# Sample stage of a streaming encoder step: group A first, and a part of the far selection moved into the prompt stage

## The chip, the cores and the metric

One Trainium2 chip, eight cores, each running the same program on its own share of the work. No core waits for another. A time is the device time of the slowest core in microseconds. TensorE (PE) multiplies matrices into PSUM; VectorE (DVE), ScalarE (ACT) and GpSimd (POOL) compute elementwise; SyncE (SP) issues transfers. Each engine works through its own instructions in order and waits on semaphores.

## What is computed

One layer of an encoder, for 2064 prompt tokens (16 of them learned) and, on each core, one stream of 16 new tokens with 1024 cached ones. Group A has 8 heads of sparse attention with one shared key and value head: an indexer scores every admissible key, and each query attends to its 256 best. Group B has 4 heads of differential attention, with two maps each:

```python
_, sel = lax.top_k(score, k_top)                       # group A
logits = einsum('bqhd,bqkd->bqhk', qa, k_sel) * DH_A ** -0.5
logits = logits - slopes_a * dist                      # -inf where not valid
o_a = einsum('bqhk,bqkd->bqhd', softmax(logits), v_sel)

logits = einsum('bqhcd,blhcd->bhcql', qb, kb) * DH_B ** -0.5 - slopes_b * dist
p = softmax(where(adm, logits, -inf))                  # group B, two maps
o_b = einsum('bhql,blhe->bqhe', p[:, :, 0] - lam * p[:, :, 1], vb)
```

Behind it stand an output projection, a squared-ReLU MLP and norms.

## The kernel before

Each core owns two tiles of 128 prompt queries, a near one (1040 keys) and a far one (2064 keys), and its stream. The program runs in stages, with a barrier of all engines between them: values and index scores, keys, `attend_sample`, `attend_prompt`, `feed_forward`.

**The selection.** There is no sort. For each row, 25 halvings search the threshold above which 256 scores lie: a pass over the row that counts, and two steps on one column (`halve_on_vector` or `halve_on_scalar`, L185 to L196). Then `close` (L198) turns scores into a mask in 11 steps, q = 0 to 10: q0 to q2 and q4 work on one column, q3, q5, q8, q9 and q10 are passes over all keys (L213, L217, L223, L225, L227), q6 is a scan (L219) and q7 a compare of int16 (L221). One semaphore orders them all. The stream's row is done when the sample stage begins. The near rows have their closing left, the far rows their last seven halvings (18 to 24) and their closing. The near tile of the prompt stage needs the near mask at its start; the far tile needs the far mask.

**`attend_sample`** (L1268). PSUM holds LG (three banks, logits), TP (three banks, transposes) and PV (two, products). PE: `logits(0)` of group B (L1356), heads 0 and 1 from keys already in SBUF, heads 2 and 3 when their transfers have landed; `logits(1)` of group A (L1363 to L1368), into LG too, when DVE has taken B's (`s_lx`); `apply(0)` and `apply(1)`: 9 transposes (L1380) in three groups, copied by ACT to PT (L1436), and products with the values (L1390). B's products are 512 columns wide, A's 64. `join` (L1410) sums the masked rows of OW, which DVE fills (L1481 and L1485). Then ACT takes squares of B's heads (L1444), POOL raises to a power (L1344), DVE scales (L1511), and PE and ACT turn the output into OT (L1416, L1450). ACT also runs far halvings 18 to 21 ahead of the exponentials (L1428), and 22 to 24 beside the first three copies. DVE runs the near closing around the two takes of logits (L1459, L1463) and its last step (L227) when DTn has been loaded anew; between and behind the two outputs it runs steps 0 to 4 of the far closing. SP issues the keys of heads 2 and 3, the cached values (L1325), the new values, the prompt's first queries, and, when B's logits are ready, the reload of DTn (L1329), over B's keys.

**`attend_prompt`** (L1527). 32 jobs: near tile (0 to 15), far tile (16 to 31), each with 8 heads of A and 8 maps of B. For each job PE makes logits (L1693), DVE adds the bias and takes the maximum (L1848, `take`), ACT the exponentials (L1790), PE transposes (L1713), ACT copies (L1806), PE multiplies with values (L1728), DVE scales the output (L1884). DVE's loop over g runs, in this order: for an even B map `combine(g)`, which merges its two maps (L1873) for job g+1 to transpose; `take(g + 3)`; the inverse of the sums; `finish(g - 1)`; and then step 5 + g of the far closing while one is left. In job g PE makes the logits of job g + 4, for which DVE must have taken those two units earlier. ACT's loop runs the copies of job g, with the exponentials of g + 2 among them. `take(16)`, the first of the far tile, waits for the whole far closing; it stands in loop 13.

Of the kernel before, what the change touches and what calls it, by code (L numbers as in the profile page):

```python
# [48 lines left out]
FAR_EARLY = 5  # L49
# [1218 lines left out]
def attend_sample(nc, cache_kb, cache_v, dist_early, qx, qT, QA, z_out, k_out, KA, S_all, DTn, DTf, choice, OT, keys_sent):  # L1268
# [7 lines left out]
    with ExitStack() as ctx:  # L1276
# [23 lines left out]
        JOINED = [LG[0:Q, i * 512:i * 512 + W] for i in range(2)]  # L1300

# [12 lines left out]
        FAR_BESIDE = (0, 1, 2)  # L1314
        far_late = choice.rows(2, S_all[:, FAR_AT:], DTf[:, :], None, far_junk[:, :])
        far = choice.far_end(S_all, DTn, DTf)
# [3 lines left out]
        @block.sync  # L1320
        def _(sp):
            sp.dma_start(KBs[:, :, PAST:SKEYS], k_out[NK:H_B, :, PKEYS:ROWS].rearrange("h p t -> p h t")).then_inc(s_kn, 16)
            for h in range(NK, H_B):
                sp.dma_start(KB[h][:, 0:PAST], cache_kb[:, h, :]).then_inc(s_kb[h], 16)
            sp.dma_start(VS[:, 0:NB, :], cache_v).then_inc(s_v, 16)  # L1325
            sp.dma_start(VS[0:Q, NB, :], z_out[PKEYS:ROWS, 2 * DH:ZCOLS]).then_inc(s_vn, 16)
            load_queries(sp, QA, qT, 0, 0, s_qa)
            sp.wait_ge(s_qk, 1)
            sp.dma_start(DTn[:, 0:STREAM_AT], dist_early[:, 0:STREAM_AT]).then_inc(s_dt, 16)  # L1329
            sp.wait_ge(s_qa, 64)  # L1330
            sp.wait_ge(s_dt, 16)
            for i, n in enumerate(keys_sent):
                sp.wait_ge(n, 16 * -(-(ROWS // TG * KBLK - i) // len(keys_sent)))
# [13 lines left out]
        def _(pe):  # L1347
            def logits(g):
                if g == 0:
                    for h in range(H_B):  # L1350
                        if h >= NK:
                            pe.wait_ge(s_kb[h], 16)
                        if h == NK:
                            pe.wait_ge(s_kn, 16)
                        for a, size in banks:
                            mm = pe.matmul(LG[:, a:a + size], QBs[:, h, :, :].rearrange("p m i -> p (m i)"),  # L1356
                                           KB[h][:, a:a + size], start=(h == 0), stop=(h == H_B - 1))
                else:
                    pe.wait_ge(s_lx, 1)
                    pe.wait_ge(s_dr, 2)  # L1360
                    for a, size in banks:
                        if a < PAST:
                            pe.matmul(LG[:, a:a + size], QAs[0:DH, :, :].rearrange("p h i -> p (h i)"),  # L1363
                                      KAs[:, a:a + size], start=True, stop=False)
                        else:
                            pe.matmul(LG[:, a:a + size], QAs[:, :, :].rearrange("p h i -> p (h i)"),
                                      KA[:, PKEYS:ROWS].bitcast(F32), start=True, stop=False)
                        mm = pe.matmul(LG[:, a:a + size], SPr[:, :], DAr[:, a:a + size], start=False, stop=True)  # L1368
                mm.then_inc(s_qk, 1)

            def apply(g):
                pe.wait_ge(s_ex, g + 1)

                def transposes(k):
                    n = g * NG + k
                    if n >= 3:
                        pe.wait_ge(s_pt, n - 2)
                    for j in GROUPS[k]:
                        rows = min(P, SKEYS - j * P)
                        tr = pe.transpose(TP[0:rows, n % 3, (j % 4) * P:(j % 4 + 1) * P],  # L1380
                                          X[g][:, j * P:j * P + rows], idn[:, :])
                    tr.then_inc(s_tr, 1)

                def products(k):
                    n = g * NG + k
# [9 lines left out]
                if g == 0:  # L1395
# [11 lines left out]
            pe.wait_ge(s_lx, 2)  # L1407
            for g in range(2):
                pe.wait_ge(s_out, g + 1)
                pe.matmul(JOINED[g], join[:, :], OW[g][:, :], start=True, stop=True).then_inc(s_join, 1)  # L1410
            for k, landed in ((0, s_oa), (1, s_fo)):
                pe.wait_ge(landed, 1)
                pe.wait_ge(s_pt, 2 * NG)
                for j in range(4):
                    c = 4 * k + j
                    tr = pe.transpose(TP[:, k, j * Q:(j + 1) * Q], O[:, c * P:(c + 1) * P], idn[0:Q, 0:Q])  # L1416
                tr.then_inc(s_ft, 1)

        @block.scalar
        def _(act):  # L1420
            act.activation(SPr[:, :], SP[:, :], ACT.Copy).then_inc(s_dr, 1)
            act.activation(DAr[:, :], bias, ACT.Copy).then_inc(s_dr, 1)
            lambda_exponentials(act, lv, s_lam)
            for h in range(HALVINGS - FAR_LATE, HALVINGS - len(FAR_BESIDE)):
                choice.halve_on_scalar(act, far_late, h)
            for g in range(2):
                act.wait_ge(s_nm, g + 1)
                act.activation(X[g][:, :], X[g][:, :], ACT.Exp, bias=nm[:, g:g + 1], scale=sl[:, 1 - g:2 - g],  # L1428
                               accum_out=sm[:, g:g + 1]).then_inc(s_ex, 1)
            for n in range(2 * NG):  # L1430
                blocks = GROUPS[n % NG]
# [6 lines left out]
                if n in FAR_BESIDE:  # L1438
                    choice.halve_on_scalar(act, far_late, HALVINGS - len(FAR_BESIDE) + FAR_BESIDE.index(n))
            act.wait_ge(s_join, 1)  # L1440
            for h in range(H_B):
# [4 lines left out]
            act.wait_ge(s_join, 2)  # L1446
            act.activation(O[:, 0:W], JOINED[1], ACT.Copy).then_inc(s_oa, 1)
            for k in range(2):
                act.wait_ge(s_ft, k + 1)
                act.activation(OT[:, 4 * k:4 * k + 4, 2 * P:OWN],  # L1450
                               TP[:, k, 0:4 * Q].rearrange("p (j q) -> p j q", j=4), ACT.Copy).then_inc(s_fc, 1)
# [3 lines left out]
        def _(dve):  # L1455
            def take(g):
                dve.wait_ge(s_qk, g + 1)
# [4 lines left out]
                else:  # L1462
                    dve.tensor_scalar(X[1][:, :], LG[:, 0:SKEYS], 1.0, -3.0e38, ALU.mult, ALU.max,  # L1463
                                      accum_out=mx[:, 1:2]).then_inc(s_lx, 1)
                dve.wait_ge(s_lx, g + 1)
                dve.tensor_scalar(nm[:, g:g + 1], mx[:, g:g + 1], sl[:, 3 - g:4 - g], None, ALU.mult).then_inc(s_nm, 1)

            def output(g):

                dve.wait_ge(s_ex, g + 1)  # L1470
# [4 lines left out]
                dve.wait_ge(s_ri, 2 + g)  # L1475
                dve.wait_ge(s_zero, 2)
                dve.wait_ge(s_pvg, NG * (g + 1))
# [49 lines left out]
def attend_prompt(nc, qT, QA, z_out, ident, lambdas, sub_g, KA, K, S_all, DTn, DTf, choice, w_blocks, OT):  # L1527
# [19 lines left out]
    with ExitStack() as ctx:  # L1547
# [71 lines left out]
        far = choice.far_end(S_all, DTn, DTf)  # L1619
        block = ctx.enter_context(nc.Block())  # L1620
# [160 lines left out]
        def _(act):  # L1781
# [38 lines left out]
            for g in range(NG):  # L1820
# [3 lines left out]
                take(g)  # L1824
            finish(TN - 1)
# [3 lines left out]
        def _(dve):  # L1829
# [100 lines left out]
            for g in range(NG):  # L1930
# [11 lines left out]
                if FAR_EARLY + g < CLOSE:  # L1942
                    choice.close(dve, far, FAR_EARLY + g)
# [438 lines left out]
```

## Time and profile before

| | us |
|---|---|
| three runs | 786.87, 789.4, 851.81 |
| median | 789.4 |
| the profiled execution | 788.45 |
| its span, slowest core (core 0) | 786.7 |
| spans of the other cores | 777.5 to 786.2 |
| busy on core 0: PE, DVE, ACT, POOL | 714.9, 513.2, 460.5, 125.1 |

The span goes from the first to the last instruction of a core. PE is busy for 91% of it, but that is an average over stages with different limits. The stretch of time that belongs to a stage is found by its lines: L1356 is the first of PE in the sample stage, L1693 the first in the prompt stage. Where a row has square brackets, they hold the idle time of the engine ahead of it and what ended it.

### The profile page before, as it was taken

How to read it: one execution, taken by the hardware profiler on the slowest of the kernel's cores; microseconds unless marked ns; L12 is line 12 of the kernel's file. 1: busy time of each engine (PE TensorE's matmuls, PEld its weight loads, DVE VectorE, ACT ScalarE, POOL GpSimd, SP SyncE). 2: the span in 40 equal slices, each digit the busy share in tenths (PEclk: the TensorE clock that was granted, in tenths of full speed). 3: DMA queues.
4: the chain of work that ended last, by engine and by line, in shares of the span. 5: the costliest groups of instructions: out<-in, count | busy, mean ns of one | idle time of the engine just before them, and what ended most of it. 6: DMA issues, size and time to landing. Idle time of an engine off the chain costs nothing. (4 is left out here: it accounts for less than half of the span.)

```text
span 786.7 us, 13106 instructions; the slowest of 8 cores (777.5 to 786.7 us)
## 1 busy us (share of the span) xinstructions
PE 714.9 (91%) x4849; PEld 672.4 (85%) x4849; DVE 513.2 (65%) x995; ACT 460.5 (59%) x838; POOL 125.1 (16%) x234
## 2 busy tenths in 40 slices
PE   4989999999679889777899999997999999999995
PEld 3778999999669889633789899996899999999995
DVE  3647888787769976754687733584757666554542
ACT  6455465598765689765356556665645555544440
POOL 1042232122317666200000100001000000000000
PEclk9999999999969999978799999999999999999997
DMA  8985575335284873480750300000855656566611
GB/s 265 301 253 168 167 246 171 115 137 168 63 225 126 173 195 98 106 242 0 201 164 1 82 1 27 2 1 4 306 181 160 174 176 174 179 182 168 181 57 57
DMA packets 47614, 112.03 MB, mean 142 GB/s; under 512 B 10400, under 2 KB 24928, under 8 KB 46912
## 3 DMA queue, kind: packets, MB, share of 16 engines
q1 hardware_dynamic: 45184, 103.42, 45.7%
q0 software_dynamic: 2368, 7.79, 2.7%
q8 instruction: 38, 0.62, 0.3%
q14 instruction: 24, 0.20, 0.1%
HBM read 96.65 MB, written 13.42 MB: 140 GB/s over the span
## 5 line engine op out<-in xcount | busy, mean ns | idle before, releaser
L623 PE MATMUL vacc<-vw_hi,vhi 128*128 128x352 f32 (+1 forms) x272 | 89.3, 328 | 3.3 <-DVE vlo L807 3.3
L623 PE MATMUL vacc<-vw_lo,vhi 128*128 128x352 f32 (+1 forms) x272 | 88.1, 324 | 0.0
L623 PE MATMUL vacc<-vw_hi,vlo 128*128 128x352 f32 (+1 forms) x272 | 88.0, 324 | 0.0
L1137 PE MATMUL kacc<-kx_hi,kw_hi 128*128 128x416 f32 x160 | 59.2, 370 | 17.3 <-DVE kw_lo L1195 11.1
L2147 DVE TENSOR_TENSOR fw_lo<-fw_raw,fw_hi 128x1024 fp32r<-128x1024 f32 x42 | 51.4, 1224 | 35.4 <-ACT fw_hi L2103 35.4
L2031 PE MATMUL facc<-fa_hi,fw_hi 128*128 128x272 f32 x256 | 74.4, 290 | 0.0
L2031 PE MATMUL facc<-fU_hi,fw_hi 128*128 128x272 f32 x256 | 74.2, 290 | 0.0
L2031 PE MATMUL facc<-fa_hi,fw_lo 128*128 128x272 f32 x256 | 74.1, 289 | 0.0
L2031 PE MATMUL facc<-fU_hi,fw_lo 128*128 128x272 f32 x256 | 74.1, 289 | 0.0
L2031 PE MATMUL facc<-fU_lo,fw_hi 128*128 128x272 f32 x256 | 73.7, 288 | 0.0
L2031 PE MATMUL facc<-fa_lo,fw_hi 128*128 128x272 f32 x256 | 73.7, 288 | 0.0
L2103 ACT ACTIVATE fw_hi<-fw_raw 128x1024 fp32r<-128x1024 f32 x42 | 44.1, 1051 | 32.7 <-PE facc L2031 27.3
L1806 ACT ACTIVATE OT<-pTP 128x512 f32<-128x512 f32 (+1 forms) x64 | 33.8, 555 | 48.9 <-PE pTP L1713 48.5
L1728 PE MATMUL pPV<-pV,OT 128*128 128x64 f32 (+2 forms) x464 | 60.3, 273 | 0.3 <-ACT OT L1806 0.3
L1728 PEld LDWEIGHTS pPV<-pV,OT 128*128 128x128 f32 (+1 forms) x464 | 57.3, 191 | 1.8 <-issue 0.8
L1137 PE MATMUL kacc<-kx_hi,kw_lo 128*128 128x416 f32 x160 | 57.8, 361 | 0.0
L1137 PE MATMUL kacc<-kx_lo,kw_hi 128*128 128x416 f32 x160 | 57.3, 358 | 0.0
L1790 ACT ACTIVATE pX<-pX,pmx 128x1040 f32<-128x1040 f32 (+1 forms) x32 | 50.8, 1588 | 6.8 <-DVE pmx L1848 6.8
L623 PEld LDWEIGHTS vacc<-vw_hi,vhi 128*128 128x128 f32 (+1 forms) x272 | 50.3, 185 | 4.5 <-issue 3.7
L623 PEld LDWEIGHTS vacc<-vw_lo,vhi 128*128 128x128 f32 (+1 forms) x272 | 50.4, 185 | 0.8
L623 PEld LDWEIGHTS vacc<-vw_hi,vlo 128*128 128x128 f32 (+1 forms) x272 | 50.4, 185 | 0.8
L2147 DVE TENSOR_TENSOR fw_lo<-S_all,fw_hi 128x1024 fp32r<-128x1024 f32 x29 | 35.5, 1225 | 24.0 <-ACT fw_hi L2103 23.9
(290 smaller groups left out, 1921.7 us busy)
## 6 DMA issues: line engine op xcount, KB each, us to landing
fw_raw<-w_blocks SPq DMA_DIRECT2D x42, 512.0 KB, 4.0
S_all<-w_blocks SPq DMA_DIRECT2D x30, 512.0 KB, 3.9
vraw<-x_tiles SPq DMA_DIRECT2D x17, 512.0 KB, 4.2
DTn<-x_groups SPq DMA_DIRECT2D x40, 208.0 KB, 3.9
vx_row<-x SPq DMA_DIRECT2D x16, 512.0 KB, 4.2
values<-vz POOLq DMA_DIRECT2D x16, 352.0 KB, 3.0
keys<-late SPq DMA_DIRECT2D x20, 208.0 KB, 3.0
pV<-values SPq DMA_DIRECT2D x4, 1024.0 KB, 13.3
```

Of the source, the lines that this page charges most:

```text
L623: mm = pe.matmul(acc[u % 3][0:rows, 0:HALF_Z], xs[i % 2][:, c, 0:rows], ws[:, c, cols], start=(c == 0 and j == 0), stop=(c == DC - 1 and j ...
L1137: mm = pe.matmul(acc[s % 4][:, 0:TG], ws[:, b, c, :], xs[i % XR][:, :], start=(c == 0 and j == 0), stop=(c == DC - 1 and j == 2))
L1728: mm = pe.matmul(pv[:, 0:size], PTr[n % 3][0:rows, j - 4 * k, :], V[0:rows, j, a:a + size], start=(j == 0), stop=(j == nb[t] - 1))
L1790: act.activation(X[g % XB][:, 0:n_of[t]], X[g % XB][:, 0:n_of[t]], ACT.Exp, bias=mx[:, g % 4, k:k + 1], scale=-1.0, accum_out=sm[:, g % 4: ...
L1806: act.activation(PTr[n % 3][0:rows, 0:size, :], TP[bank_use[("p", n)] % 2][0:rows, 0:size, :], ACT.Copy).then_inc(s_pt, 1)
L2031: mm = pe.matmul(acc[u % ACC][:, 0:T], w[s % WR][:, c, :], a, start=first and i == 0, stop=last and i == 2)
L2103: act.activation(w_hi[s % WR][:, :, :], w_raw[s % RAW], ACT.Copy).then_inc(s_whi, 1)
L2147: dve.tensor_tensor(w_lo[s % WR][:, :, :], w_raw[s % RAW], w_hi[s % WR][:, :, :].bitcast(F32), ALU.subtract).then_inc(s_wlo, 1)
```

## The change

In the sample stage the order of the two groups is turned round (`ORDER = (1, 0)`): A's logits come first, into the banks of TP, and wait for ACT's two conversions (`s_dr`) only behind the first product; B's follow into LG. A's transposes, products and join come first too, the join behind the first group of B's products; ACT runs B's exponentials behind the copies of A. A's half of the output is turned ahead of B's join. ACT runs far halvings 18 (ahead of A's exponentials), 19 and 20 (behind them). The near closing is cut at other places, and no step of the far closing is left here. SP issues the reload of DTn when both groups' logits are there.

In the prompt stage ACT runs far halvings 21 to 24, one behind each of jobs 0 to 3, with junk in the upper half of X[3]. DVE runs the far closing in loops 4 to 10.

```diff
-FAR_EARLY = 5
+FAR_BESIDE = 3
...
-            sp.wait_ge(s_qk, 1)
+            sp.wait_ge(s_qk, 2)
             sp.dma_start(DTn[:, 0:STREAM_AT], dist_early[:, 0:STREAM_AT]).then_inc(s_dt, 16)
...
-                    pe.wait_ge(s_lx, 1)
-                    pe.wait_ge(s_dr, 2)
                     for a, size in banks:
                         if a < PAST:
-                            pe.matmul(LG[:, a:a + size], QAs[0:DH, :, :].rearrange("p h i -> p (h i)"),
+                            pe.matmul(TP_flat[:, a:a + size], QAs[0:DH, :, :].rearrange("p h i -> p (h i)"),
                                       KAs[:, a:a + size], start=True, stop=False)
...
+                        if a == 0:
+                            pe.wait_ge(s_dr, 2)
...
+            def join_heads(i):
+                g = ORDER[i]
+                pe.wait_ge(s_lx, 2)
+                pe.wait_ge(s_out, i + 1)
+                pe.matmul(JOINED[g], join[:, :], OW[g][:, :], start=True, stop=True).then_inc(s_join, 1)
...
                 for k in range(1, NG):
                     transposes(k)
                     products(k - 1)
+                    if i == 1 and k == 1:
+                        join_heads(0)
...
-            logits(0)
-            logits(1)
+            for g in ORDER:
+                logits(g)
             apply(0)
             apply(1)
...
+            turn_outputs(0, s_oa)
+            join_heads(1)
+            turn_outputs(1, s_fo)
...
+            early = range(HALVINGS - FAR_LATE, HALVINGS - FAR_LATE + FAR_BESIDE)
+            choice.halve_on_scalar(act, far_late, early[0])
+            exponentials(0)
+            for h in early[1:]:
+                choice.halve_on_scalar(act, far_late, h)
             for n in range(2 * NG):
+                if n == NG:
+                    exponentials(1)
...
-            close(near, range(8))
+            close(near, range(4))
             take(0)
-            close(near, range(8, 10))
+            close(near, range(4, 10))
             take(1)
+            output(0)
             dve.wait_ge(s_dt, 16)
             close(near, range(10, CLOSE))
-            output(0)
-            close(far, range(3))
             output(1)
             dve.wait_ge(s_gb, 1)
-            dve.wait_ge(s_join, 1)
-            close(far, range(3, FAR_EARLY))
+            dve.wait_ge(s_join, 2)
...
+        LATE = range(HALVINGS - FAR_LATE + FAR_BESIDE, HALVINGS)
+        CLOSE_AT = {4: range(0, 3), 5: range(3, 4), 6: range(4, 6), 7: range(6, 7), 8: range(7, 9), 9: range(9, 10),
+                    10: range(10, CLOSE)}
...
                 take(g)
+                for h in LATE[g:g + 1]:
+                    choice.halve_on_scalar(act, far_late, h)
...
-                if FAR_EARLY + g < CLOSE:
-                    choice.close(dve, far, FAR_EARLY + g)
+                for q in CLOSE_AT.get(g, ()):
+                    choice.close(dve, far, q)
```

## Rows read from the trace of the kernel before

**Rows 1.** Cores: span and mean granted clock.

```profile
core 0: 786.7 us, clock 0.962
...
core 3: 786.2 us, clock 0.958
```

**Rows 2.** Timeline of the sample stage: start, duration, engine, line, operation, count.

```profile
330.87 5.72 PE L1356 MATMUL sLG<-DTn,QBs 128*128 128x512 f32 x12 [4.55 <-PEq L79]
...
338.29 4.05 PE L1356 MATMUL sLG<-sKBs,QBs 128*128 128x512 f32 x12 [1.70 <-DMA sKBs<-cache_kb]
...
343.68 1.12 PE L1363 MATMUL sLG<-OT,QAs 64*128 64x512 f32 x2 [1.34 <-DVE smx L1459]
...
348.71 0.38 PE L1368 MATMUL sLG<-sDAr,sSPr 16*128 16x16 f32 x1
...
350.66 1.25 ACT L1428 ACTIVATE sX<-sX,snm,sl 128x1040 f32<-128x1040 f32 x1 [5.40 <-DVE snm L1466]
...
352.54 6.57 PE L1390 MATMUL sPV<-sVS,sPT 128*128 128x512 f32 x8 [1.55 <-ACT sPT L1436]
...
359.06 4.65 PE L1390 MATMUL sPV<-sVS,sPT 128*128 128x512 f32 x10
```

**Rows 3.** The same timeline, behind B's products, to the prompt stage.

```profile
363.86 1.68 DVE L1481 TENSOR_SCALAR sOW<-sPV,sri,srw 32x128 f32<-32x128 f32 x4 [9.67 <-PE sPV L1390]
...
367.33 1.03 PE L1410 MATMUL sLG<-sOW,joins 128*16 128x512 f32 x2
...
370.02 2.36 DVE L213 TENSOR_SCALAR_CACHE_REDUCE DTn<-S_all,choice_v 128x2064 int16<-128x2064 f32 x1
...
370.39 1.05 POOL L1344 TENSOR_TENSOR sfs<-sfs,shalf 16x4 f32<-16x4 f32 x1
...
374.42 0.22 ACT L1450 ACTIVATE OT<-sTP 128x64 f32<-128x64 f32 x1 [1.96 <-PE sTP L1416]
...
376.17 6.82 PE L1693 MATMUL pLG<-KA,QA 128*128 128x260 f32 x28 [1.79 <-PEq L79]
```

**Rows 4.** Stretch, length, PE, PEld, DVE, ACT, POOL busy, PEclk, DMA share, GB/s.

```profile
346.00:348.00 2.00, 2.00 (x3) 0.28 (x1) 0.42 (x1) 0.00 (x0) 0.00 (x0) 0.50 1.11 220
```

**Rows 5.** The same view: jobs 6 and 7, and a B pair, near tile.

```profile
411.80:416.10 4.30, 4.30 (x37) 4.12 (x36) 1.73 (x6) 2.37 (x5) 0.00 (x0) 1.00 0.00 0
416.10:420.80 4.70, 4.45 (x37) 4.07 (x35) 2.69 (x7) 3.51 (x7) 0.00 (x0) 1.00 0.02 3
...
426.40:431.70 5.30, 5.30 (x45) 5.03 (x45) 4.86 (x15) 3.75 (x7) 0.74 (x2) 1.00 0.00 0
```

**Rows 6.** Timeline: the transposes of the first B pair, job 9.

```profile
420.87 1.09 PE L1713 MATMUL pTP<-pidn,pX 128*128 128x128 f32 x8 [0.32 <-DVE pX L1873]
```

**Rows 7.** Tile sVS, the values, and the step that waits for DTn.

```profile
L1325 SPq DMA_DIRECT2D sVS<-cache_v x1: 539/539/539, 333.3 to 333.3; - x1
...
DMA to landing us min/median/max: 12.8/13.2/13.5
...
352.75 1.24 DVE L227 SCALAR_TENSOR_TENSOR S_all<-sD,DTn 128x1040 f32<-128x1040 int16 x1 [2.12 <-DMA DTn<-dist_early]
```

**Rows 8.** Core 3: durations in ns, then first and last start, lines L1356, L1693.

```profile
L1356 PE MATMUL sLG<-DTn,QBs x12: 179/593/1115, 331.0 to 336.5; 128*128 128x512 f32 x8, 128*128 128x16 f32 x4
...
L1693 PE MATMUL pLG<-KA,QA x160: 277/319/585, 373.7 to 476.6; 128*128 128x344 f32 x96, 128*128 128x260 f32 x64
```

**Rows 9.** Timeline of ACT, sample stage: two far halvings in a row.

```profile
334.99 2.02 ACT L185 ACTIVATE sfar_junk<-S_all,choice_v 128x2064 int8<-128x2064 f32 x1
...
337.87 2.02 ACT L185 ACTIVATE sfar_junk<-S_all,choice_v 128x2064 int8<-128x2064 f32 x1
```

**Rows 10.** Timeline, jobs 1 to 3: scan, what waits for it, int16 compare.

```profile
390.46 4.45 DVE L219 TENSOR_TENSOR_SCAN DTn<-DTn 128x2064 int16<-128x2064 int16 x1
...
395.57 0.75 PE L1693 MATMUL pLG<-KA,QA 128*128 128x260 f32 x4 [1.28 <-DVE pmx L1848]
...
396.60 0.75 DVE L221 TENSOR_SCALAR DTn<-DTn,choice_v 128x2064 int16<-128x2064 int16 x1
```

More of the change, by code:

```diff
@@ L1300, in attend_sample @@
         JOINED = [LG[0:Q, i * 512:i * 512 + W] for i in range(2)]
+        TP_flat = TP[:, :, :].rearrange("p b c -> p (b c)")
+        ORDER = (1, 0)
+        first, second = ORDER
         s_kn, s_v, s_vn, s_dt, s_zero, s_qa = (sem(n) for n in ("s_kn", "s_v", "s_vn", "s_dt", "s_zero", "s_qa"))
@@ L1313, in attend_sample @@
         far_junk = sb("far_junk", [P, SLOT_KEYS[1]], I8)
-        FAR_BESIDE = (0, 1, 2)
         far_late = choice.rows(2, S_all[:, FAR_AT:], DTf[:, :], None, far_junk[:, :])
-        far = choice.far_end(S_all, DTn, DTf)
         block = ctx.enter_context(nc.Block())
@@ L1400, in apply @@
                     products(k - 1)
+                    if i == 1 and k == 1:
+                        join_heads(0)
                 products(NG - 1)
-            logits(0)
-            logits(1)
+            for g in ORDER:
+                logits(g)
             apply(0)
             apply(1)
[L1407 to L1417, printed above, removed]
+            turn_outputs(0, s_oa)
+            join_heads(1)
+            turn_outputs(1, s_fo)
         @block.scalar
@@ L1422, in _, with exponentials @@
             act.activation(DAr[:, :], bias, ACT.Copy).then_inc(s_dr, 1)
[L1423 to L1427, printed above, removed]
+            def exponentials(i):
+                g = ORDER[i]
+                act.wait_ge(s_nm, i + 1)
                 act.activation(X[g][:, :], X[g][:, :], ACT.Exp, bias=nm[:, g:g + 1], scale=sl[:, 1 - g:2 - g],
                                accum_out=sm[:, g:g + 1]).then_inc(s_ex, 1)
+            lambda_exponentials(act, lv, s_lam)
+            early = range(HALVINGS - FAR_LATE, HALVINGS - FAR_LATE + FAR_BESIDE)
[3 more added lines that the diff above has]
+                choice.halve_on_scalar(act, far_late, h)
             for n in range(2 * NG):
+                if n == NG:
+                    exponentials(1)
                 blocks = GROUPS[n % NG]
@@ L1437, in _ @@
                                TP[0:rows, n % 3, 0:len(blocks) * P], ACT.Copy).then_inc(s_pt, 1)
-                if n in FAR_BESIDE:
-                    choice.halve_on_scalar(act, far_late, HALVINGS - len(FAR_BESIDE) + FAR_BESIDE.index(n))
             act.wait_ge(s_join, 1)
+            act.activation(O[:, 0:W], JOINED[first], ACT.Copy).then_inc(s_oa, 1)
+            act.wait_ge(s_ft, 1)
+            act.activation(OT[:, 0:4, 2 * P:OWN], TP[:, 0, 0:4 * Q].rearrange("p (j q) -> p j q", j=4), ACT.Copy)\
+                .then_inc(s_fc, 1)
+            act.wait_ge(s_join, 2)
             for h in range(H_B):
@@ L1445, in _ @@
                                accum_out=fs[0:Q, h:h + 1]).then_inc(s_fq, 1)
[L1446 to L1451, printed above, removed]
+            act.wait_ge(s_ft, 2)
+            act.activation(OT[:, 4:8, 2 * P:OWN], TP[:, 1, 0:4 * Q].rearrange("p (j q) -> p j q", j=4), ACT.Copy)\
+                .then_inc(s_fc, 1)
             act.wait_ge(s_fc, 2)
@@ L1455, in _, with take @@
         def _(dve):
-            def take(g):
-                dve.wait_ge(s_qk, g + 1)
+            def take(i):
+                g = ORDER[i]
+                dve.wait_ge(s_qk, i + 1)
                 if g == 0:
```

38 lines of the change are left out of this document (25 added, 13 removed).

## The prediction

> **What bounds the kernel now.** I read the spans of the cores first, then the busy time by stretch, then the order of instructions in the sample stage, then the same in the first half of the prompt stage. The spans [rows 1] say that cores 0 and 3 end within 0.5 us of each other: a gain on core 0 alone is worth little. The profiled execution took 788.45 us for a span of 786.7, so 1.75 us lie around it; the sum below is made against 788.45. The median of the runs, 789.4, is 0.95 above that, inside their spread.
>
> Two stages are touched. The sample stage on core 0 runs from 330.87 to 374.64, and the prompt stage begins at 376.1 [rows 2, 3]. In it TensorE has one chain: logits of B, then of A, transposes and products of B, then of A. Logits of B: 5.72 us for two heads from a cold start, 4.05 for the other two, with 1.7 us of waiting for keys between. Logits of A: from 343.68 to 349.09, 5.4 us. Products of B: from 352.54 to 363.86, 11.3 us [rows 2]. The clock is part of that: between 346 and 348 PE is busy all the time at 0.50, which is 1.2 GHz [rows 4], and eight passes of B's products take 6.57 us where the ten entries after them take 4.65 [rows 2]. Behind the products stands a tail of 10.8 us to 374.64 [rows 3].
>
> In the prompt stage each of 32 jobs (one head or map of one query tile) passes through DVE, ACT and PE. In the near tile a group A job takes 4.30 us, with PE busy all of it and DVE only 1.73 [rows 5]; a pair of group B jobs takes 5.3 us with PE busy 5.30 and DVE 4.86, and most of what DVE has left are gaps of 0.1 to 0.2 between its dependent instructions. The transposes of a B pair wait for DVE's combination of its two maps [rows 6]. So in the A jobs PE is the limit and DVE has room; in the B jobs both are full. This decides the change.
>
> **The sample stage.** A goes first. Its keys and queries lie in SBUF when the stage begins, and its logits go to the banks of the transposes, which nothing uses yet, so B's logits no longer have to be taken before A's begin. The added wait for s_dr holds PE only after its first bank, and ACT's two conversions are over by then. A's logits 5.4, from 330.87 to 336.3; B's 5.72 + 4.05 = 9.8, to 346.1 (if all ran at the high level, 2 x 4.05 = 8.1, to 344.4). The wait for keys, 1.7 us, is gone: PE reaches the third head after they have landed at 338.29 [rows 2]. But A's products now need the cached values, which were hidden: issued at 333.3, landing 13.5 us later, at 346.8 [rows 7]. B's logits and the values therefore end together, and what the new order saves on the one it can't have before the other.
>
> From 346.8: A's transposes and products lay between B's products and the first join, 363.86 to 367.33 [rows 3], so 3.5 us, of which 0.4 (the first transposes) run before the values land: to 349.9. B's exponentials wait on ACT for A's third copy, by an estimate near 349.1. Before, 1.9 us passed from the start of the exponentials that ran last, 350.66, to the first product, with the transposes already made [rows 2]; with them I take 2.7, so B's products begin at 351.8, only 0.7 before their old start. For their length the bounds are 11.3 (as before) and 8.4 (18 passes like the later ones, [rows 2]); with A's join, 0.5, they end between 360.7 and 363.6. I take 363.3, near the row, since before them stand A's short products and waits, as before. The Trainium skill (TensorE: Matmul & The Clock Gate, "What's actually happening") says that the default state is throttled and that activity releases it; by that, 10 us of B's logits just ahead would let B's products start at 2.4 GHz, and the stage would end at 368.7. The trace speaks against taking it: PE was busy throughout from 346 to 348 and still at 0.50 [rows 4].
>
> The tail of 10.8 loses two things: B's join waited for A's products from 365.54 to 367.33 (1.8), and when POOL's power was ready at 371.44, DVE was in a pass of the far closing until 372.4 (1.0) [rows 3]. A's half of the output is joined, transposed and copied beside B's products. That leaves 8.0: the stage ends at 371.3, 3.3 us earlier on core 0 (5.9 at the lower bound). The four halvings that leave ACT and the far closing that leaves DVE lie here beside work of PE and save nothing else. SP now waits for B's logits before it issues the reload of DTn. Before, this was issued when they ended too, landed at 352.75 [rows 7] behind the values and the query loads, and only the last step of the near closing waits for it, some 7 us before DVE is needed for B's output: nothing.
>
> Core 3 needs 42.7 us from its stage's start to the prompt stage, 331.0 to 373.7 [rows 8], where core 0 needs 45.3. The new stage takes 371.3 + 1.5 - 330.87 = 41.9 on either: core 3 gains 0.8, and ends 0.5 before core 0 as it is. For the slowest core I put -2 us (0 to -4).
>
> **The four halvings on ACT.** Each follows the copies of jobs 0 to 3. A halving of 2064 keys goes by every 2.88 us [rows 9]. In an A job ACT is busy 2.37 us of 4.30 [rows 5], in one stretch from the first copy to the third; with a halving behind it 2.37 + 2.88 = 5.25. ACT becomes the limit by 0.95 a job; the last halving has no small steps behind its pass of 2.02, and with the reading of its sum I take 2.2, so 0.25: 3 x 0.95 + 0.25 = 3.1. Against it stands a stall that goes: before, the scan of 4.45 us in job 1 kept DVE from the next logits and PE stood 1.28 us [rows 10]. Net +1.8 (bounds 0 and 3.1).
>
> **The closing on DVE.** Before, three small steps and two others ran in the sample stage, and the rest in jobs 0 to 5, all A jobs with room. Now they run in loops 4 to 10. Loop 4 waits for the last halving and does only one-column steps. Loop 5 does a pass of 2.36 us [rows 3], in a job with 2.6 us of room [rows 5]: nothing. From loop 6 on, one-column steps not counted, there come a pass in loop 6, the scan of 4.45 in loop 7, a step of 0.75 and a pass in loop 8, a pass in loop 9, a pass in loop 10: 2.36 + 4.45 + 0.75 + 3 x 2.36 = 14.6 [rows 3, 10]. DVE's room up to the first combination is 2.57 + 2.01 = 4.6 [rows 5]. DVE is in order, so behind the scan stands combine(8), for which job 9's transposes wait; behind loop 8 and 9's steps stand take(12) and combine(10), for which jobs 9 and 11 wait; behind loop 10's, take(14) and combine(12). The lead of three jobs in the takes does not help, as a combination is needed by the very next job. So 14.6 - 4.6 = 10.0 us land on the path: 2.36 + 4.45 - 4.6 = 2.2 before job 9, 0.75 + 2 x 2.36 = 5.5 before job 11 and 2.36 before job 13. Since PE is full in a pair it can't win them back. Bounds: 8 (the gaps between dependent instructions take up 2) and 11 (they stall more).
>
> **Sum.** 788.45 - 2 + 1.8 + 10.0 = 798.25, say 798.3: slower by 1.2%. By the bounds: -4 + 0 + 8 = +4 and 0 + 3.1 + 11 = +14, so 792.5 to 802.5. The feed-forward stage is untouched, its first weights are loaded in the prompt stage as before.
>
> **Rivals.** (1) The closing stays hidden, and the kernel is not slower. For it: takes run three jobs ahead into four buffers. It decides if DVE can absorb all 10.0 us before loop 12; then 788.45 - 2 + 1.8 = 788.3, and 786.3 with the sample stage at its lower bound. Against it: a B pair with DVE at 4.86 of 5.3 [rows 5], and PE's wait behind the combination [rows 6]. 0.13. (2) PE's waits let its clock fall. The largest, before job 11, comes out at up to 5.5 us above. After the pauses of the sample stage the clock stood at 0.50 [rows 4], while over the near tile's jobs it is 1.00 [rows 5]. A pair at 1.2 GHz takes up to 5.3 us more, of which about half lies behind DVE: +3, so 801.3. The Trainium skill (the same page, "HAM oscillation") says that a wait between bursts of matmuls throttles the clock again, so that each burst starts cold; by it this would come twice, and 804. 0.12. (3) The sample stage gains nothing and loses 3 (values later than 346.8, or A's products too at 1.2 GHz): 803.3. 0.06.
>
> **Numbers.** My forecast 0.69, the rivals 0.13, 0.12 and 0.06. The forecast's own range is 792.5 to 802.5. From 792 to 804.5 holds nearly all of it with rivals 2 and 3, which leaves out rival 1 and the ends: about 0.82. About 2% is what a measurement of this kernel can tell from no change: 773.6 and 805.2 around the median. Faster than that needs 15 us, which no sum here gives: 0.01. Slower than that needs rival 2 or 3 on top of the upper bounds: 0.07. Within: 0.92.
>
> **What would show it.** In the profile after: A's products begin when the values land, 16 us into the stage, and B's end about 32.5 into it; ACT has almost no idle time in jobs 0 to 3, which are 5.2 us apart; DVE is busy without a pause from job 6 to job 12, and PE stands before jobs 9, 11 and 13 with DVE's combination as releaser, 10 us in sum. The prediction is wrong if PE has no such waits and the pairs stay 5.3 us apart, or if the sample stage differs by more than 2 us from 42 on every core.

## The result, and the profile after

The changed kernel takes 799.93 us (median of four runs, 798.68 to 801.52) where the kernel before took 788.82 on the same chip: a ratio of 1.015, 95% interval 1.012 to 1.0181. It is slower by 1.5%, inside the 2% that the prediction named. (Ratios here and below leave out runs that a slowed die disturbed; medians do not.)

The profiled execution took 799.83 us. Its cores, span and mean granted clock, to be held against [rows 1]:

```profile
core 0: 793.5 us, clock 0.960
...
core 2: 797.1 us, clock 0.951
...
core 5: 798.0 us, clock 0.952
```

Core 5 is now the last. Its span is 11.3 us longer than core 0's before, and the stretches say where. Taken from the first matmul of the sample stage to the first of the prompt stage, and from there to the last product of the prompt stage: before, core 0, 45.3 and 167.7; after, core 5, 46.9 and 177.5. That is +1.6 and +9.8; the stage's start (-0.4) and the feed-forward stage (+0.3) make the rest. The sample stages of the eight cores were 40.9 to 45.3 before (median 41.9) and are 40.6 to 46.9 after (median 41.4): two of them, on cores 2 and 5, are 46.4 and 46.9, a third, on core 6, 44.2, five 40.6 to 41.6. The prompt stage was 166.7 to 167.7 on seven cores and is 177.3 to 178.1 on seven. The time behind the last product is 240.4 to 245.2 before and 241.1 to 246.1 after, from core to core; this spread, which is there without the change too, and that of the starts have a part in which core is last.

**The sample stage where it went well.** PE of core 0, timeline; the rows answer to [rows 2, 3]:

```profile
330.15 1.86 PE L1362 MATMUL sTP<-OT,QAs 64*128 64x512 f32 x2 [4.55 <-PEq L79]
...
336.23 6.19 PE L1357 MATMUL sLG<-DTn,QBs 128*128 128x512 f32 x12
342.27 4.03 PE L1357 MATMUL sLG<-sKBs,QBs 128*128 128x512 f32 x12
346.15 1.07 PE L1400 MATMUL sTP<-idn,sX 128*128 128x128 f32 x8
347.47 1.10 PE L1410 MATMUL sPV<-sVS,sPT 128*128 128x64 f32 x8 [0.25 <-ACT sPT L1458]
...
350.28 1.09 PE L1400 MATMUL sTP<-idn,sX 128*128 128x128 f32 x8 [0.40 <-ACT sX L1441]
351.62 3.70 PE L1410 MATMUL sPV<-sVS,sPT 128*128 128x512 f32 x8 [0.25 <-ACT sPT L1458]
...
356.33 4.65 PE L1410 MATMUL sPV<-sVS,sPT 128*128 128x512 f32 x10
...
370.73 1.64 PE L1719 MATMUL pLG<-KA,QA 128*128 128x260 f32 x6 [1.79 <-PEq L79]
```

PE has no wait for keys and only small ones for ACT, and B's first eight passes take 3.70 us, where they took 6.57 before. **Where it went badly**, core 5, the same view:

```profile
330.50 2.04 PE L1362 MATMUL sTP<-OT,QAs 64*128 64x512 f32 x2 [4.55 <-PEq L79]
...
347.06 0.63 PE L1400 MATMUL sTP<-idn,sX 128*128 128x128 f32 x4
...
350.79 0.63 PE L1400 MATMUL sTP<-idn,sX 128*128 128x128 f32 x4 [3.10 <-DMA sVS<-cache_v]
...
352.29 2.42 PE L1410 MATMUL sPV<-sVS,sPT 128*128 128x64 f32 x10
...
354.64 1.97 PE L1400 MATMUL sTP<-idn,sX 128*128 128x128 f32 x8
...
356.44 4.93 PE L1410 MATMUL sPV<-sVS,sPT 128*128 128x512 f32 x8
```

PE stands 3.10 us for the cached values. Their transfer, issued at 333.2, landed after 17.2 us, at 350.4:

```profile
L1326 SPq DMA_DIRECT2D sVS<-cache_v x1: 433/433/433, 333.2 to 333.2; - x1
...
DMA to landing us min/median/max: 16.7/17.0/17.2
```

Behind the wait everything is slower than on core 0: eight transposes 1.97 against 1.09, eight passes 4.93 against 3.70. The windows show why; the first row is core 0, the other core 5 (columns as in [rows 4]):

```profile
351.00:364.00 13.00, 10.95 (x31) 3.94 (x29) 4.51 (x12) 2.03 (x6) 0.00 (x0) 1.00 0.00 1
...
351.00:364.00 13.00, 13.00 (x46) 7.89 (x45) 3.83 (x11) 4.04 (x8) 0.00 (x0) 0.74 0.13 31
```

The granted clock is 1.00 on the one and 0.74 on the other. Counted from each stage's start, the resumed transposes come 3.8 us later on core 5 (20.3 against 16.5), the products take 1.9 longer, and the tail to the prompt stage 0.7: but for rounding, the 6.3 us between 46.9 and 40.6.

**The prompt stage.** The halvings on ACT, core 5 (timeline of ACT, jobs 1 and 2), are 5.0 us apart:

```profile
393.10 2.00 ACT L185 ACTIVATE pX<-S_all,choice_v 128x2064 int8<-128x2064 f32 x1
...
395.85 1.06 ACT L1832 ACTIVATE OT<-pTP 128x512 f32<-128x512 f32 x2
...
398.11 2.00 ACT L185 ACTIVATE pX<-S_all,choice_v 128x2064 int8<-128x2064 f32 x1
```

And the closing on DVE, with the transposes that wait for it (core 5, timeline of DVE and PE; before, the first of these transposes was that of [rows 6]):

```profile
418.41 4.45 DVE L219 TENSOR_TENSOR_SCAN DTn<-DTn 128x2064 int16<-128x2064 int16 x1
...
423.25 1.30 DVE L1901 SCALAR_TENSOR_TENSOR pX<-pX,pcf 128x1040 f32<-128x1040 f32 x1
...
424.61 1.97 PE L1739 MATMUL pTP<-pidn,pX 128*128 128x128 f32 x8 [2.84 <-DVE pX L1901]
...
426.98 2.37 DVE L223 SCALAR_TENSOR_TENSOR DTn<-S_all,choice_v,DTn 128x2064 int16<-128x2064 f32 x1
...
430.80 2.36 DVE L225 SCALAR_TENSOR_TENSOR DTn<-S_all,choice_v,DTn 128x2064 int16<-128x2064 f32 x1
...
433.58 1.30 DVE L1901 SCALAR_TENSOR_TENSOR pX<-pX,pcf 128x1040 f32<-128x1040 f32 x1
...
434.93 1.10 PE L1739 MATMUL pTP<-pidn,pX 128*128 128x128 f32 x8 [2.00 <-DVE pX L1901]
...
436.92 2.30 DVE L227 SCALAR_TENSOR_TENSOR S_all<-DTn,DTf 128x2064 f32<-128x2064 int16 x1
...
441.18 1.30 DVE L1901 SCALAR_TENSOR_TENSOR pX<-pX,pcf 128x1040 f32<-128x1040 f32 x1
```

The combinations (L1901) start 10.33 and 7.60 us apart, and between the first two DVE is busy 9.93 of 10.33:

```profile
423.25:433.58 10.33, 8.32 (x43) 7.79 (x43) 9.93 (x16) 3.86 (x7) 0.00 (x0) 0.67 0.00 1
```

Jobs are told apart by their first transposes. From one job's to the next, in us; each entry is the same within 0.1 on five to eight of the cores, and the closing's (7-9 to 13-15) on all eight:

| from job to job | 0-1 | 1-2 | 2-3 | 3-4 | 4-5, 5-6, 6-7 | 7-9 | 9-11 | 11-13 | 13-15 |
|---|---|---|---|---|---|---|---|---|---|
| before | 4.61 | 4.22 | 5.73 | 4.28 | 4.28 each | 4.76 | 5.58 | 5.30 | 8.38 |
| after | 4.61 | 4.80 | 5.07 | 5.00 | 4.28 each | 7.29 | 10.33 | 7.60 | 8.61 |

The closing costs 2.53 + 4.75 + 2.30 + 0.23 = 9.8 us, from job 7 to job 15. The halvings cost 0.52 + 0.79 + 0.72 = 2.03 over the pace of 4.28, and 1.4 comes back at 1-2 and 2-3, where the scan of before had its stall: 19.48 against 18.84 over jobs 0 to 4, net 0.64.

### The profile page after: what moved, and what is told of

The parts are those of the page before. It is cut to its first block and busy times, and to the rows that moved or that the text cites. A ratio compares the mean times of both kernels' runs of the same rounds, so it can differ in the third digit from the quotient of the medians.

```text
span 798.0 us, 13107 instructions; the slowest of 8 cores (789.5 to 798.0 us)
## 1 busy us (share of the span) xinstructions
PE 719.7 (90%) x4849; PEld 677.3 (85%) x4849; DVE 510.8 (64%) x995; ACT 460.0 (58%) x838; POOL 127.9 (16%) x234
## 5 line engine op out<-in xcount | busy, mean ns | idle before, releaser
L2131 ACT ACTIVATE fw_hi<-fw_raw 128x1024 fp32r<-128x1024 f32 x42 | 44.2, 1051 | 33.1 <-PE facc L2059 27.3
L1739 PE MATMUL pTP<-pidn,pX 128*128 128x128 f32 (+1 forms) x312 | 47.2, 278 | 6.0 <-DVE pX L1901 5.6
```

The costliest lines, as they stand in the source:

```text
L1739: tr = pe.transpose(bank[0:rows, j - 4 * k, :], X[g % XB][:, j * P:j * P + rows], idn[:, :])
L2131: act.activation(w_hi[s % WR][:, :, :], w_raw[s % RAW], ACT.Copy).then_inc(s_whi, 1)
```

## The experiments

Three theories: that the loss is the scan and the passes on DVE in jobs that leave it no room (the passes theory, mine), that it is the late values in the sample stage, or that it is the clock falling behind PE's new waits.

**1. The new order of the sample stage alone.**

```diff
-                for h in LATE[g:g + 1]:
-                    choice.halve_on_scalar(act, far_late, h)
...
+                if n == NG + 1:
+                    for h in (HALVINGS - 4, HALVINGS - 3):
+                        choice.halve_on_scalar(act, far_late, h)
             act.wait_ge(s_join, 1)
             act.activation(O[:, 0:W], JOINED[first], ACT.Copy).then_inc(s_oa, 1)
+            for h in (HALVINGS - 2, HALVINGS - 1):
+                choice.halve_on_scalar(act, far_late, h)
...
+        CLOSE_AT = {0: range(0, 4), 1: range(4, 6), 2: range(6, 7), 3: range(7, 8),
+                    4: range(8, 9), 5: range(9, 10), 6: range(10, 11)}
```

> The new order of the sample stage alone: all seven far halvings are back in the sample stage (21 and 22 behind the fifth copy on ACT, 23 and 24 behind the copy of O), and the far closing runs from the first job on, one step earlier in the jobs of group A than the scan needs, so that its last pass stands in job 6. Passes theory (the loss is made by DVE's passes among the B jobs): the prompt stage is back at 167 to 168 us from its first logits to its last products, the jobs from 8 on keep their 5.6 and 5.3 us, and the whole takes 787 to 791. Values theory (the loss is made in the sample stage, where A's products wait for the cached values): the loss stays, 793 or more. Clock theory (PE's pauses in the prompt stage lower its clock): no pauses there, 787 to 791 as well.

Measured: 793.96 us (median of 10), ratio 1.0037, interval 1.0004 to 1.0071. The prompt stage is 167.6 to 168.1 on five cores and the jobs from 7 on are again 4.76, 5.58, 5.30 apart. The three other cores have 170.3 to 170.7: the scan now makes PE wait 1.60 us behind job 3, and on these three the clock falls there, so that jobs 3 to 5 take 13.38 us in place of 10.33. The windows of these two jobs, core 2 and then core 1:

```profile
389.97:400.30 10.33, 8.73 (x72) 8.18 (x71) 8.84 (x16) 4.86 (x10) 0.00 (x0) 1.00 0.43 121
...
396.74:410.12 13.38, 11.78 (x73) 11.18 (x72) 8.92 (x16) 5.10 (x10) 0.00 (x0) 0.74 0.50 129
```

The sample stage is 40.1 to 42.7 on six cores, and 47.2 and 46.9 on cores 0 and 7. Core 0, timeline of PE:

```profile
352.74 1.00 PE L1400 MATMUL sTP<-idn,sX 128*128 128x128 f32 x4 [3.26 <-DMA sVS<-cache_v]
```

So the loss of 10 us belongs to the prompt stage, and the order by itself gains nothing on the slowest core: late values turn up on another pair of cores. By the time alone this could not be told: the 787 to 791 of the passes theory was missed, and 793.96 lies in the range of the values theory. It is the length of the prompt stage that decides.

**2. The prompt stage's part alone**, on the kernel before: its sample stage keeps its order, and halvings 21 to 24 and the whole closing go to the jobs.

```diff
-            for h in range(HALVINGS - FAR_LATE, HALVINGS - len(FAR_BESIDE)):
+            for h in range(HALVINGS - FAR_LATE, HALVINGS - FAR_LATE + FAR_BESIDE):
...
-                if n in FAR_BESIDE:
-                    choice.halve_on_scalar(act, far_late, HALVINGS - len(FAR_BESIDE) + FAR_BESIDE.index(n))
...
-            close(far, range(3))
...
-            close(far, range(3, FAR_EARLY))
...
+                for h in LATE[g:g + 1]:
+                    choice.halve_on_scalar(act, far_late, h)
...
-                if FAR_EARLY + g < CLOSE:
-                    choice.close(dve, far, FAR_EARLY + g)
+                for q in CLOSE_AT.get(g, ()):
+                    choice.close(dve, far, q)
```

> The old order of the sample stage, with far halvings 21 to 24 and the far closing in the prompt stage as in the changed kernel. Passes theory: the prompt stage takes 177 to 178 us, the job that holds combine(8) 7.3, the pair behind it 10.3; the sample stage is about 1 us shorter than before, since no far pass stands ahead of the scaling of O: 797 to 799. Values theory: the values are hidden again, so no more than 794.

Measured: ratio 1.0106, interval 1.0065 to 1.0146; 799.88 us in the profiled execution, just above the 797 to 799 expected. The prompt stage is 177.1 to 179.5, the jobs 7.29, 10.33 and 7.60 apart as in the changed kernel; the sample stage, without four of its halvings and the far steps, 39.9 to 42.7 (median 41.0, 0.9 less than before, as expected). The late values have no part in the 10 us. The two halves, 0.37% for the order and 1.06% for this, add up to 1.4%, where the whole change costs 1.5%.

**3. The changed kernel without the scan and three passes.** Closing steps 6 to 9 are left out of the computation; step 10 stays in loop 10.

```diff
-        CLOSE_AT = {4: range(0, 3), 5: range(3, 4), 6: range(4, 6), 7: range(6, 7), 8: range(7, 9), 9: range(9, 10),
-                    10: range(10, CLOSE)}
+        CLOSE_AT = {4: range(0, 3), 5: range(3, 4), 6: range(4, 6), 10: range(10, CLOSE)}
```

> The changed kernel without steps 6 to 9 of the far closing (the scan, the int16 compare and two passes, 9.9 us of DVE work); the far tile of group A is then computed with a mask that is not the selection. What is left of the closing among the B jobs is one pass of 2.3 us in job 10. Passes theory: the waits before jobs 9 and 11 go, the prompt stage takes 167.0 + 0.6 for the halvings + 2.3 = 170, and the time falls by 7.5 to about 792.5. Clock theory: the same waits go, and with them more than the work left out: 789 or less. Values theory: the prompt stage matters little, 796 or more.

Measured: ratio 1.0055, interval 1.0033 to 1.0077. The prompt stage is 169.4 to 171.3. From job 7 on: 4.76, 5.58, 7.15, 8.61. What is left is the last pass, 1.85 + 0.23. (Values came late here too: PE waits for them 1.05 to 2.65 us on six cores, and the longest stage is 45.5 us, on core 1.) The 7.3 us before jobs 9 and 11 are gone with the steps, and the loss against the kernel before shrinks from 1.5% to 0.55%, by some 7.5 us. (The expected 792.5 is a ratio of 1.0047 to the 788.82 of before. In microseconds this kernel took 797.17 in its profiled execution, but the kernel before had a median of 791.48 beside it.) This settles the passes theory as to place, and by the stage's length as to size.

**4. The values of A's products first.** The changed kernel, with the 64 columns of the values that group A needs in a transfer of their own, ahead of the keys.

```diff
+            sp.dma_start(VS[:, 0:NB, 0:DH], cache_v[:, :, 0:DH]).then_inc(s_va, 16)
+            sp.dma_start(VS[0:Q, NB, :], z_out[PKEYS:ROWS, 2 * DH:ZCOLS]).then_inc(s_vn, 16)
             sp.dma_start(KBs[:, :, PAST:SKEYS], ...
...
-            sp.dma_start(VS[:, 0:NB, :], cache_v).then_inc(s_v, 16)
+            sp.dma_start(VS[:, 0:NB, DH:VCOLS], cache_v[:, :, DH:VCOLS]).then_inc(s_v, 16)
...
+                pe.wait_ge(s_v if i else s_va, 16)
```

> The changed kernel, with the cached values of group A (64 of 576 columns) and the new values issued ahead of the keys, the values of group B where all stood. Values theory: A's products no longer wait; the sample stage takes 40 to 41 us on every core, none of them 46, and the slowest core gains 4 to 5: about 795.5. Passes theory: the prompt stage stays at 177 to 178 us; what the sample stage gives back is the 4 to 5 us of the cores with late values and at most 1 on the others, so 795 to 798.

Measured: 802.43 us, ratio 1.0124, interval 1.0091 to 1.0157. Tile sVS, core 0 (three transfers; the last is B's columns):

```profile
DMA to landing us min/median/max: 3.8/4.2/14.5
```

No core waits for values, and all eight sample stages are 40.1 to 42.6. The late values did make the 46 to 47 us. But the slowest core gains nothing that shows, and both forecasts, 795.5 and 795 to 798, were missed: the prompt stage's 177.1 to 178.7 stay, the cores start their sample stages up to 5 us apart (330.2 to 335.5), and the time behind the last product is 241.1 to 245.9. Core 3, which starts last and has 245.3 there, was the last.

The two longest stages, 42.3 on core 2 and 42.6 on core 6, are not the work of a long wait. PE's waits there are the same 0.25 and 0.40 us as on the other six cores, and yet the clock fell, on these two alone. Timeline of PE, core 2, and the windows from there on, core 2 and then core 0:

```profile
351.55 1.97 PE L1402 MATMUL sTP<-idn,sX 128*128 128x128 f32 x8 [0.40 <-ACT sX L1443]
...
351.55:361.50 9.95, 9.95 (x26) 4.82 (x27) 3.59 (x11) 1.94 (x4) 0.00 (x0) 0.83 0.09 29
...
352.30:362.00 9.70, 9.45 (x28) 3.98 (x29) 3.59 (x11) 1.83 (x4) 0.00 (x0) 1.00 0.26 65
```

**5 and 6. One pass, in a B pair or in an A job.** The kernel before, with closing step 10 moved from loop 5 to loop 10, or to loop 6.

```diff
-                if FAR_EARLY + g < CLOSE:
+                if FAR_EARLY + g < CLOSE - 1:
                     choice.close(dve, far, FAR_EARLY + g)
+                if g == 10:
+                    choice.close(dve, far, CLOSE - 1)
```

(and `g == 6` in the other.)

> The kernel before, with only the last pass of the far closing (step 10) moved from loop 5 of the prompt stage to loop 10, among the B jobs. Passes theory: combine(12) is late by the whole pass, the interval between the transposes of jobs 11 and 13 grows from 5.30 to 7.6 us and no other changes by more than 0.3: the prompt stage is 2.3 to 2.5 longer. If the lead of the takes hides a pass, the interval stays 5.3.

> The kernel before, with the same pass moved from loop 5 to loop 6, still an A job, where DVE stands idle 2.57 us. Passes theory: nothing changes, 4.28 and 4.76 between the transposes of jobs 6, 7 and 9. If what counts is only how late the pass comes, a part of the 2.3 us shows.

Measured, one execution each: in loop 10, 7.15 us from job 11 to 13 and 8.61 from 13 to 15 in place of 5.30 and 8.38, so 1.85 + 0.23 for a pass of 2.30; in loop 6, every interval as before. I had expected 7.6 for the 7.15: the 0.44 us by which DVE's busy time falls short of a pair's 5.30 [rows 5] can be used. On four of the eight cores the next interval was 9.8 to 9.9 and not 8.61, behind the same wait of 0.81 us. The windows of that pair, core 0 and then core 3:

```profile
432.40:441.00 8.60, 7.31 (x49) 6.48 (x50) 7.91 (x21) 4.60 (x7) 0.79 (x2) 1.00 0.75 186
...
432.40:441.00 8.60, 8.15 (x47) 7.73 (x47) 6.90 (x19) 4.55 (x7) 0.78 (x2) 0.80 0.81 186
```

There the clock fell to 0.80 in the mean, and with PE full it costs 1.2 to 1.3 us.

**7. The changed kernel's closing, a loop earlier**, so that less of it meets B pairs.

```diff
+        CLOSE_AT = {4: range(0, 4), 5: range(4, 6), 6: range(6, 7), 7: range(7, 9), 8: range(9, 10), 9: range(10, 11)}
```

> The changed kernel, with the closing spread over loops 4 to 9 instead of 4 to 10: steps 0 to 3 in loop 4, 4 and 5 in loop 5, the scan in 6, steps 7 and 8 in 7, 9 in 8 and 10 in 9. Passes theory: the room of one more A job is used, 2.4 us: the waits before jobs 9, 11 and 13 and in the A jobs sum to 7.4 instead of 9.8, most of what is left before jobs 9 and 11, and the pair of job 13 is back at 5.3. Clock theory: the waits change place, not sum.

Measured, in one execution of 801.91 us: on cores 5 and 6 the jobs from 7 on are 8.20, 9.47, 5.58 and 8.42 apart, which is 3.44 + 3.89 + 0.28 + 0.04 = 7.65 over before, where 7.4 was expected and the changed kernel has 9.8. Core 3 has 7.3. On the five others the pair 11-13 is longer, 6.93 to 6.98 on three and 8.07 and 8.13 on two, and the sum over before is 8.8 and 10.0: half or all of the gain is lost again. The windows of that pair, core 0 and then core 5:

```profile
431.60:438.50 6.90, 6.90 (x43) 6.56 (x44) 5.63 (x16) 3.64 (x7) 0.74 (x2) 0.75 0.01 2
...
428.79:434.37 5.58, 5.58 (x44) 5.14 (x45) 5.18 (x15) 3.75 (x7) 0.74 (x2) 1.00 0.00 0
```

PE is busy all the time in both; the difference is the clock, 1.35 to 1.4 us. On cores 2 and 4, with the 8.07 and 8.13, it stood at 0.64 and 0.63: 2.5 us. So the clock theory has a part here, on five cores of eight.

**8. The order kept, the closing taken back, the values of A first.** Two halvings before A's exponentials, three behind them, two behind the fifth copy; closing steps 0 to 5 around B's output, 6 to 10 in loops 1 to 5.

```diff
+            for h in early[:2]:
+                choice.halve_on_scalar(act, far_late, h)
+            exponentials(0)
+            for h in range(early[2], HALVINGS - 2):
+                choice.halve_on_scalar(act, far_late, h)
...
+        CLOSE_AT = {1: range(6, 7), 2: range(7, 8), 3: range(8, 9), 4: range(9, 10), 5: range(10, 11)}
```

> The new order of the sample stage with the values of A issued first, all seven far halvings in the sample stage where ACT waits (18 and 19 ahead of A's exponentials, 20 to 22 behind them, 23 and 24 behind the fifth copy), steps 0 to 5 of the far closing where DVE waits there, and steps 6 to 10 in loops 1 to 5 as in the kernel before. Passes theory: the sample stage takes 40 to 42.5 us on every core, the prompt stage 166.5 to 167.3, and the whole is 0 to 2 us faster than the kernel before, ratio 0.997 to 1.000. Values theory: the gain is 3 us or more.

Measured: 791.91 us, ratio 0.997, interval 0.9908 to 1.0031: as before. The prompt stage is 166.3 to 166.6 on seven cores, 0.7 under before (on core 6 it is 172.3, as its jobs 0 to 2 took 14.2 us in place of 8.8, at a granted clock of 0.64). The sample stage missed its forecast: 43.7 to 44.1 on six cores, 41.0 and 41.5 on two. Timeline of PE, first core 1 and then core 7:

```profile
347.47 1.10 PE L1413 MATMUL sPV<-sVS,sPT 128*128 128x64 f32 x8 [1.53 <-ACT sPT L1462]
...
350.40 1.97 PE L1403 MATMUL sTP<-idn,sX 128*128 128x128 f32 x8
352.20 5.50 PE L1413 MATMUL sPV<-sVS,sPT 128*128 128x512 f32 x8
...
345.67 1.10 PE L1413 MATMUL sPV<-sVS,sPT 128*128 128x64 f32 x8 [0.57 <-ACT sPT L1462]
...
349.82 3.70 PE L1413 MATMUL sPV<-sVS,sPT 128*128 128x512 f32 x8 [0.25 <-ACT sPT L1462]
```

On core 1 ACT was in a halving until 346.84, and PE waited 1.53 us for its copy. The eight passes right behind the wait still take 1.10; what comes next goes at about half the rate. The waits on the eight cores are 0.57 and 0.69 where the stage is short, 0.79 to 1.54 where it is long.

**9. One halving less ahead of that copy.** The edit is shown against experiment 8; far closing step 5 goes back to loop 0.

```diff
-            for h in range(early[2], HALVINGS - 2):
+            for h in range(early[2], HALVINGS - 3):
...
-                    for h in (HALVINGS - 2, HALVINGS - 1):
+                    for h in (HALVINGS - 3, HALVINGS - 2):
...
+            choice.halve_on_scalar(act, far_late, HALVINGS - 1)
...
-            close(far, range(4))
             output(1)
-            close(far, range(4, 6))
+            close(far, range(5))
```

> The version before this one (order turned, values of A first, the whole selection back in the sample stage and loops 0 to 5) had stages of 43.7 to 44.1 us on six cores and 41.1 and 41.5 on two. On core 1 PE waited 1.53 us for ACT's first copy, which stood behind a halving, and then its eight transposes took 1.97 and eight passes of B's products 5.50; on core 7 the wait was 0.57, and the same took 1.09 and 3.70. Here one halving less stands ahead of that copy (it moves behind the fifth copy, the last one behind the copy of A's output), and the far steps 0 to 4 stand behind B's output on DVE, the rest in loops 0 to 5 as in the kernel before. Clock theory: without the wait of over 1 us B's products run at the high level on all cores: stage 40.2 to 41.5 on at least seven cores, eight passes 3.7 and not 5.5. Rival (the two sorts of cores differ by something else, such as when the clock was last raised): still 44 on several cores. Prompt stage 166.7 to 167.7 as before, with 5.7 us between jobs 2 and 3. Slowest core: 785.5 to 788.5 where the kernel before has 788.8, ratio 0.995 to 1.0.

Measured: all eight sample stages 40.5 to 41.5, the prompt stage 166.7 to 167.0. Core 2, timeline of PE:

```profile
350.59 1.10 PE L1413 MATMUL sPV<-sVS,sPT 128*128 128x64 f32 x8 [0.25 <-ACT sPT L1462]
...
354.74 3.70 PE L1413 MATMUL sPV<-sVS,sPT 128*128 128x512 f32 x8 [0.25 <-ACT sPT L1462]
```

The wait is 0.25 on every core, the clock is 1.00 behind it on all eight, and the six cores' 2.5 us are gone, as the clock theory said. It is not the whole rule, as in experiment 4 two cores lost the clock behind waits as small as these. The time, 788.36 in the profiled execution, is the kernel before's (ratio 0.9979, interval 0.9834 to 1.0125). So the new order, with everything else put right, is worth some 0.5 to 1 us of stage on a typical core, less than these runs can show; the cores' starts, 326.0 to 333.3, and the time behind the last product, 241.1 to 246.1, decide which is last.

## Why the prediction was right, and where it was not

798.3 was forecast and 799.93 measured, in the range; slower by 1.5% where 1.2% was forecast. Of its three terms one was right and two were off, against each other.

- **The closing on DVE, +10.0: right.** 9.8 us. By place: 2.53 for 2.2 before job 9, 4.75 for 5.5 before job 11, 2.30 for 2.36 before job 13, and 0.23 behind it. The passes in loops 5 and 6 were free as said, and DVE is busy nearly without a pause from job 6. The jobs came apart as forecast, but PE did not stand all that time: its waits before jobs 9, 11 and 13 sum to 5.6 us on core 5, where 10 were forecast. From job 9 to job 11 its own work took longer instead, 8.3 us in place of 5.58, at a slower clock (below). Rival 1, that it stays hidden, falls: one pass alone costs 1.85 + 0.23 in a B pair and nothing in an A job (experiments 5 and 6), so a lead of three jobs in the takes hides at most 0.45 of 2.30.
- **The four halvings, +1.8: mis-sized, +0.64.** Not 5.25 us a job but 4.80, 5.07 and 5.00. 2.88 is the distance between two halvings in a row, of which the second needs the first's last small step. A copy needs nothing of it: it starts 2.75 after the halving does (393.10 to 395.85), and the next halving 2.26 behind that, which is the 5.0 of jobs 2 and 3. The first halving cost 0.52 and the fourth nothing. What comes back at the scan's old place is 1.4, with 1.28 forecast.
- **The sample stage, -2: the step that failed, +1.6 on the slowest core.** By its own rows the term was -1.3 and not -2, as core 3, which gains 0.8, ends only 0.5 before core 0. And two of its parts were wrong, in opposite directions. First, "I take 363.3, near the row": B's products were costed nearly at the length of before. On core 0 they run from 351.62 to 360.8, 9.2 with A's join in it, where I had 11.5, since the clock is 1.00 through the whole stretch. The last copy ends 39.05 us behind the stage's start, where I had 40.4, and its stage is 40.6 where I had 41.9. The Trainium skill (TensorE: Matmul & The Clock Gate, "What's actually happening") says that activity releases the throttle, and by it I had worked out an end 37.8 us behind the start, and weighed against it. The trace agrees with the page on the clock of these products; the end came later than by that sum, as the logits took 16.0 us in place of 15.2 and B's products began 0.5 later. The row at 346 to 348 [rows 4] showed a clock still low behind a pause; it did not show what ten us of unbroken matmuls do.
- Second, "landing 13.5 us later, at 346.8" was one core's row taken for all. On core 5 the landing came 19.9 us after the stage's start, on core 2 19.2, on core 6 17.8, and rival 3's mechanism (values later than 346.8) set in there: PE waits 3.10, 3.03 and 1.69 us, and then the clock is low for the products. In experiments 1 and 3 it was other cores. The trace before had the spread already: the values landed 14.4 to 17.6 us after the stage's start, 15.9 on core 0, and on four of the eight cores PE waited for values (the second, small transfer, right behind the first) even there. Core 7 before, timeline of PE:

```profile
347.06 1.09 PE L1380 MATMUL sTP<-idn,sX 128*128 128x128 f32 x4 [1.15 <-DMA sVS<-values]
```

  As the slowest core makes the time, a transfer with such a spread, put on the path, can cost up to its worst case. I had given this 0.06.
- **Rival 2, the clock, was there, and cost nothing in the pairs.** Behind the same wait of 2.84 to 2.85 us before job 9 it fell on all eight cores. The transposes right behind the wait took 1.97 us on five cores, 1.47 on one and 1.09 on two (cores 1 and 4), where the fall came only after them: from 417.80 to 421.00 core 1 has 0.67. And yet 9-11 took 10.32 or 10.33 on all eight: DVE set the pace and hid it. Where DVE is not the limit the same fall costs 1.2 to 2.5 us a pair (experiments 5 and 7), 3.05 over two A jobs (experiment 1) and about 2.5 in the sample stage (experiments 8 and 9). The Trainium skill (the same page, "HAM oscillation") says that waits between bursts make the clock fall back. At this wait the trace agrees, on all eight cores.
- The wait of SP before DTn's reload, and its later landing, cost nothing, as said: the step that needs it starts at 352.51 on core 0, right behind A's output on DVE, and waits for nothing.

The three terms on the slowest core: -2 became +1.6, +1.8 became +0.64 and +10.0 became 9.8; core 0 before had also lost 0.6 in its first job, which core 5 has not, and the start differs by 0.4. That the sum came within 1.6 us is in part luck: the misses of the first two terms, +3.6 and -1.2, and the lost 0.6 partly cancel.

## What to carry to other kernels

Before work is moved from one stage to another, count the idle time of its engine in each job it lands on and whether a neighbour waits for that engine within the same job: a pass of 2.3 us was free in one kind of job and cost 2.1 in the next kind. When a reorder puts a transfer on the path, read its landing on every core and take the worst, not the slowest core's own; issuing the few columns that are needed first, ahead of all else, took that risk away. And a wait of TensorE is to be priced with what follows it: where the clock fell and PE was full behind the wait, the slower clock cost 1.2 us behind a wait of 0.81, 2.5 behind 1.5, and 2.6 behind 3.10.

## What the runs showed that I had not expected

- The clock's fall is not settled by the wait's length alone. In experiment 8 waits of 0.57 and 0.69 us kept 1.00 and waits of 0.79 to 1.54 lost it. But in experiments 1, 3 and 7 waits of 1.05 to 1.98 for the values kept 1.00 on seven cores, and 0.81 split the cores four to four (experiment 5); all waits of 2.65 us and more lost it in the sample stages, and in experiment 4 two cores of eight lost it with none above 0.40. What tells such cores apart stays open.
- It can fall some time behind the wait: on core 1 of experiment 8 the eight passes right behind the wait of 1.53 us took 1.10 us, as on core 7, and only the next matmuls were slow. Cores 1 and 4 of the changed kernel show the same behind the wait of 2.84 us before job 9.
- The same transfer of the values landed 14.4 us after its issue on core 0 and 17.2 on core 5 of one execution, while a part of it issued first landed in 4.2 to 5.7 on the eight cores of experiment 4.
